# Three token groups instead of two in a decoder layer step

**Trace summary.** The page is one execution under the profiler, slowest core; times in us unless marked ns, Lnnn a source line. Parts: engine busy times, 40 slices in busy tenths (PEclk is TensorE's granted clock), DMA queues, the critical chain, the costliest instruction groups (busy, mean ns, idle before and its releaser), DMA issues.

```text
span 1852.2 us, 20994 instructions
## 1 busy us (share of the span) xinstructions
PE 1626.7 (88%) x7330; PEld 938.0 (51%) x7330; DVE 1166.1 (63%) x3034; ACT 427.5 (23%) x861; POOL 1003.0 (54%) x1069
## 2 busy tenths in 40 slices
PE   8999998999888899999996997788776677888797
PEld 7888897876555465656662563123321111141134
DVE  1120226967687764776768665778887858776642
ACT  2330202224442122232211222111322111130122
POOL 0000003655565555655566766667777777776775
PEclk9999999999997799999998999999999999999999
DMA  7335634999999999999999999999999999999997
GB/s 297 137 117 221 230 114 190 369 413 411 395 400 413 414 384 411 412 412 409 411 410 386 380 411 413 408 408 409 408 409 409 409 410 393 409 405 375 408 409 288
DMA packets 173190, 672.22 MB, mean 363 GB/s; under 512 B 20727, under 2 KB 24439, under 8 KB 159262
## 3 DMA queue, kind: packets, MB, share of 16 engines
q0 software_dynamic: 151520, 546.94, 74.7%
q1 hardware_dynamic: 21422, 123.81, 17.2%
q10 hardware_dynamic: 144, 0.13, 0.0%
HBM read 663.40 MB, written 7.41 MB: 362 GB/s over the span
## 4 chain that ended last, share of the span: by engine, by line
PE 45%; DMA 23%; DVE 16%; POOL 9%; issue 5%; ACT 2%; SPq 0%; ACTq 0%; DVEq 0%; POOLq 0%
PE PJ L1762 17%; DMA at<-in_u_tab,idx 12%; DMA at<-in_v_tab,idxV 10%; PE PJ L1635 8%; PE Y L1810 6%; DVE at L1496 6%; PE PJ L1619 5%; POOL at L787 4%; POOL at L769 4%; PE PJ L1646 2%; DVE at L1363 1%; PE PJ L1721 1%; PE PJ L1658 1%; PE PJ L1712 1%; PE PJ L1728 0%
## 5 line engine op out<-in xcount | busy, mean ns | idle before, releaser
L769 POOL DMA_INDIRECT at<-in_u_tab,idx x512 | 484.5, 946 | 557.0 <-DVEq L1381 300.8
L1496 DVE CUSTOM_DVE_ANT_0 at<-at,XD 128x1024 f32<-128x1024 f32 x512 | 615.4, 1215 | 221.1 <-DMA at<-in_u_tab,idx 209.8
L1810 PE MATMUL Y<-at,at 128*32 128x512 f32 x1920 | 563.5, 636 | 126.9 <-DMA at<-in_v_tab,idxV 123.1
L787 POOL DMA_INDIRECT at<-in_v_tab,idxV x512 | 487.7, 953 | 262.6 <-issue 133.9
L1762 PE MATMUL PJ<-at,at 128*128 128x264 f32 (+2 forms) x1920 | 411.7, 373 | 10.3 <-ACT at L947 4.3
L1762 PEld LDWEIGHTS PJ<-at,at 128*128 128x128 f32 x1920 | 344.6, 192 | 83.1 <-issue 21.3
L1810 PEld LDWEIGHTS Y<-at,at 128*32 128x32 f32 x1920 | 118.7, 114 | 508.3 <-DMA at<-in_v_tab,idxV 284.7
L1635 PE MATMUL PJ<-at,at 128*128 128x256 f32 (+2 forms) x960 | 220.6, 388 | 4.8 <-DVE at L1338 2.6
L1635 PEld LDWEIGHTS PJ<-at,at 128*128 128x128 f32 (+2 forms) x960 | 166.7, 177 | 56.4 <-issue 11.9
L1619 PE MATMUL PJ<-at,at 128*128 128x256 f32 (+1 forms) x640 | 142.1, 380 | 0.0
L1619 PEld LDWEIGHTS PJ<-at,at 128*128 128x128 f32 (+1 forms) x640 | 107.2, 170 | 33.2 <-issue 6.6
(11 more groups left out here) (280 smaller groups left out, 1368.8 us busy)
## 6 DMA issues: line engine op xcount, KB each, us to landing
at<-in_w_blk SPq DMA_DIRECT2D x72, 1024.0 KB, 7.9
at<-in_w_q SPq DMA_DIRECT2D x16, 1024.0 KB, 9.0
at<-in_w_o SPq DMA_DIRECT2D x8, 1024.0 KB, 7.5
at<-in_u_tab,idx POOLq DMA_INDIRECT x512, 13.7
at<-in_v_tab,idxV POOLq DMA_INDIRECT x512, 12.1
at<-in_state SPq DMA_DIRECT2D x4, 1024.0 KB, 8.1
out_st_s<-at SPq DMA_DIRECT2D x4, 1024.0 KB, 8.7
at<-in_w_pg SPq DMA_DIRECT2D x2, 2048.0 KB, 13.2
```

What stands on the lines that cost most here:

```text
L769: pool.indirect_dma_start(ubuf[slot], None, u_tab, bass.IndirectOffsetOnAxis(rows_of, 0)).then_inc(u_in[slot], 16)
L787: pool.indirect_dma_start(vbuf[slot], None, v_tab, bass.IndirectOffsetOnAxis(rows_of, 0)).then_inc(v_in[slot], 16)
L1496: v.tensor_tensor_reduce(out=t, in0=t, in1=XD[:, :], scale=1.0, scalar=0.0, op0=ALU.mult, op1=ALU.add, accum_out=hraw[:, n % 2, k:k + 1]). ...
L1810: last = mm(Y[32 * c:32 * c + 32, s, :], wpadV[d // PAIR % 2][:, g, :], vbuf[slot][:, 512 * s:512 * s + 512], start=False, stop=final)
```

**Old kernel.**

- time, median of 3 runs: 1853.95 us (1850.29 to 1855.82)
- profiled execution: 1853.95 us, span 1852.2 us
- first gather (GpSimd, L769): at 303.07 us
- TensorE busy: 1626.7 us (88%)
- VectorE, ScalarE, GpSimd busy: 63%, 23%, 54%
- moved by DMA: 672.22 MB: 546.94 MB by the gathers' queue, 123.81 MB by the queue of the plain loads and stores
- moved before 300 us: 202, 188, 210 and 2 GB/s over 0-100, 100-200, 200-260, 260-300 us, so 51.7 MB
- matmuls of the second group's column products (264 columns): 896, 213.9 us
- sums of the v rows (L1810): 1920 matmuls, 563.5 us
- waits, the longest: GpSimd for the first indices 300.8 us; the sums' weight loads for gathered v rows 284.7 us; the dot products for gathered u rows 209.8 us

**Task.**

```python
def _layer(x, p, S0, ...):
    proj = x @ w_in                       # 1024 x 6160
    ua, va, q, k, v, r, gk_low, g_a, g_b = jnp.split(proj, splits, axis=-1)
    va_n = _layernorm(gelu(va), ln_v_g, ln_v_b)
    y_a = _chunk_spatial_gate(gelu(ua), va_n, w_s, b_s)        # chunks of 128 tokens
    o, S_new = _gla(qf, kf, vf, log_a, S0)                     # state runs on through the tokens
    y_b = silu(r) * norm(o)
    m = sigmoid(g_a) * (y_a @ w_br_a) + sigmoid(g_b) * (y_b @ w_br_b)
    x1 = _layernorm(ALPHA * x + m @ w_o, ln1_g, ln1_b)
    x2 = _layernorm(ALPHA * x1 + _peer(x1, ...), ln2_g, ln2_b)
    return x2 + (p @ w_pe) * sigmoid(x2 @ w_pg), S_new, va_n[:, L - c:]

def _peer(x, w_q, keys, u_tab, v_tab):                         # per token, 8 heads
    q = norm(x @ w_q); s = q @ keys
    idx, gate = top 16 of the sums of the two halves' top 16
    h = gelu(einsum('thkd,td->thk', u_tab[idx], x))
    return einsum('thk,thkd->td', gate * h, v_tab[idx])
```

**Patch.** The first phase holds tile 0 alone. Tile 1 becomes a group of its own, laid over the slots from step -1 to step 5, and the group of tiles 2, 3 and the samples is laid over the slots from step 5 to step 13. Each of the three groups reads the weights. The buffers of the blocks loaded ahead, the separate half of the branch product for tile 1, and two extra u buffers of steps 1 to 4 are dropped.

```diff
-TILES = ((0, 1), (2, 3, NT))
-NG = (256, 256 + S)
+TILES = ((0,), (1,), (2, 3, NT))
+LAST = len(TILES) - 1
+NG = (128, 128, 256 + S)
+SECOND_BY, THIRD_FROM = (5, 2), (5, 3)
...
+def single(g):
+    q, r, gb = columns(g, "q"), columns(g, "r"), columns(g, "gb")
+    v = [natural(g, "v", i) for i in range(4)]
+    att, o, kv, ot = ([("job", g, name, i, g) for i in range(2)] for name in ("att", "o", "kv", "ot"))
+    out = [("job", g, "low", 0)] if g == 0 else []
+    out += q[:2] + [("job", g, "decay", h) for h in range(H)] + [("soft", g)] + q[2:] + [("scan", g)] + columns(g, "k")
+    out += v[0] + [("decays", g)] + v[1] + v[2] + v[3]
+    out += [att[0], r[0], r[1], o[0], kv[0], r[2], att[1], r[3], r[4], o[1], kv[1], r[5], r[6], ("rms", g), r[7]]
+    gb = gb[4:] + gb[:4]
+    out += gb[:2] + ot + gb[2:] + columns(g, "brb")
+    if g:
+        out += spread_norm("normv", g)
+    for i in range(4):
+        out += natural(g, "va", i)
+    out += weave(columns(g, "ua"), [("vln", g, part) for part in range(2)])
+    out += weave(columns(g, "ga"), [("job", g, "z", half, g) for half in range(2)])
+    return out + (weave(columns(g, "bra"), spread_norm("norm1", g)) if g else columns(g, "bra"))
...
-    behind = spread_over(wq[3:PH] + turn(0, "t1", 1) + wq[PH:] + mixers(1) + close + wq2[:1], (-1, 7), (13, 6))
-    behind.update(spread_over(wq2[1:], (13, 10), (15, 15)))
+    behind = spread_over(wq[0][5:] + mixers(1) + wo[1] + x1[1] + turn(1, "t1", 1) + wq[1], (-1, 2), SECOND_BY)
+    for table in (spread_over(mixers(LAST) + close + wq2[:1], THIRD_FROM, (13, 6)), spread_over(wq2[1:], (13, 10), (15, 15))):
+        for at, events in table.items():
+            behind[at] = behind.get(at, []) + events
...
-HELD_BLOCKS = [("wo", i, half) for i in range(2) for half in range(2)] + [("wq", 0, 0), ("wq", 0, 1), ("wq", 1, 0), ("wq", 3, 1)]
...
-STREAM = stream_of(0) + stream_of(1)
+STREAM = [b for g in range(len(TILES)) for b in stream_of(g)]
...
-EARLY_FROM, EARLY_TO = u_number(1, 3), u_number(5, 0)
-EARLY = [UB + 2, UB + 3]
```

More of the change, by code:

```diff
@@ L61, in group @@
 def group(j):
-    return 0 if j < 2 else 1
+    return min(j, LAST)
 def rows(j):
@@ L78, in local, with span @@
     return slice(128 * (j % 2), 128 * (j % 2) + 128) if j < NT else slice(256, CW)
+def span(g):
+    return local(g) if g < LAST else slice(0, CW)
 def columns(g, name):
@@ L88, in natural @@
     return [("job", g, name, i, j) for j in TILES[g]]
[L91 to L98, removed]
 def weave(a, b):
@@ L109, in weave, with spread_norm @@
     return out
-def spread_norm(name):
-    return [("job", 1, name, i, c) for i in range(2) for c in range(2)]
+def spread_norm(name, g=LAST):
+    return [("job", g, name, i, c) for i in range(2) for c in range(2)]
+def single(g):
[15 more added lines that the diff above has]
+    return out + (weave(columns(g, "bra"), spread_norm("norm1", g)) if g else columns(g, "bra"))
 def mixers(g):
+    if g < LAST:
+        return single(g)
     j0, j1 = TILES[g][:2]
@@ L122, in mixers @@
     v = [natural(g, "v", i) for i in range(4)]
[L123 to L128, removed]
+    out = q + columns(g, "k") + low + [("scaled",)] + v[0] + decay + [("soft", g)] + v[1] + [("scan", g)] + v[2] + [("decays", j0)]
+    out += v[3] + [("decays", j1), ("decays", NT)]
     r = columns(g, "r")
@@ L134, in mixers @@
     gb = gb[4:] + gb[:4]
[L135 to L150, removed]
+    out += ot[j0] + [("job", g, "sk", 0, NT)] + gb[:1] + ot[j1]
+    for h in range(H):
+        out += [("head", h)] + [("job", g, "outer", h, pair) for pair in range(4)] + [("query", h)]
+        out += gb[2 * h + 1:min(2 * h + 2, 7)] + [("job", g, "os", h, NT)] + gb[2 * h + 2:min(2 * h + 3, 7)]
+    va = [natural(g, "va", i) for i in range(4)]
+    out += [("rms", NT)] + gb[7:] + va[0] + ot[NT] + va[1] + va[2] + va[3]
+    out += columns(g, "brb") + spread_norm("normv")
     vln = [("vln", j, part) for j in TILES[g] for part in range(2)]
-    out += weave(ua, vln)
+    out += weave(columns(g, "ua"), vln)
     out += weave(columns(g, "ga"), [("job", g, "z", half, j) for j in TILES[g] for half in range(2)])
-    out += weave(columns(g, "bra"), spread_norm("norm1")) if g else branch(0)
-    return out
+    return out + weave(columns(g, "bra"), spread_norm("norm1"))
 def out_rows(g):
@@ L171, in cost @@
         return 3.5
-    if e[0] == "job" and late(e):
-        return 2.2
+    if e[0] == "job" and e[1] < LAST and e[2] in ("q", "k", "r", "gb", "ua", "ga", "bra", "brb"):
+        return 2.0
     if e[0] == "job":
@@ L197, in rest @@
 def rest(j):
-    return turn(1, "t2", j) + [("job", 1, w, s, j) for s in range(4) for w in ("pg", "pe")]
+    return turn(LAST, "t2", j) + [("job", LAST, w, s, j) for s in range(4) for w in ("pg", "pe")]
 def choice(j, h):
@@ L240, in finish_part @@
 def finish_part(c):
-    return [("mix", c), ("job", 1, "part turn", c), ("job", 1, "part gate", c), ("gate", c)]
+    return [("mix", c), ("job", LAST, "part turn", c), ("job", LAST, "part gate", c), ("gate", c)]
 def closing(c, i):
@@ L259, in plan @@
     x1 = [[("x1", j, part) for part in range(2)] for j in range(NT + 1)]
[L260 to L268, removed]
-    behind = spread_over(wq[3:PH] + turn(0, "t1", 1) + wq[PH:] + mixers(1) + close + wq2[:1], (-1, 7), (13, 6))
-    behind.update(spread_over(wq2[1:], (13, 10), (15, 15)))
+    wo = [[("job", j, "wo", i, j) for i in range(4)] for j in range(LAST)]
+    wq = [[("job", j, "wq", i, j) for i in range(PH)] for j in range(LAST)]
+    first, second = choice(0, 0), choice(0, 1)
+    out = mixers(0) + wo[0][:2] + [("first stats",)] + wo[0][2:] + x1[0] + [("row copy", 0), ("job", 1, "low", 0)] + turn(0, "t1", 0)
+    out += wq[0][:1] + first[:2] + wq[0][1:2] + first[2:4] + second[:2] + wq[0][2:3] + first[4:5] + second[2:3] + wq[0][3:4]
+    out += first[5:] + second[3:4] + wq[0][4:5] + second[4:6]
+    close = out_rows(LAST) + [e for j in TILES[LAST] for e in x1[j]]
+    close += [e for j in TILES[LAST] for e in turn(LAST, "t1", j)]
+    wq2 = queries(LAST)
+    behind = spread_over(wq[0][5:] + mixers(1) + wo[1] + x1[1] + turn(1, "t1", 1) + wq[1], (-1, 2), SECOND_BY)
+    for table in (spread_over(mixers(LAST) + close + wq2[:1], THIRD_FROM, (13, 6)), spread_over(wq2[1:], (13, 10), (15, 15))):
+        for at, events in table.items():
+            behind[at] = behind.get(at, []) + events
     behind.setdefault((END, 10), []).append(("order", NT - 1))
@@ L276, in plan @@
         for e in events:
-            if e[:3] == ("job", 1, "wo"):
+            if e[0] == "job" and e[1] and e[2] == "wo":
                 takes.setdefault(divmod(TOPK * n + k + 1, TOPK), []).append(("take", e))
@@ L286, in plan @@
                 behind.setdefault(divmod(TOPK * at[0] + at[1] + 3 + k, TOPK), []).append(("take", e))
-    taken = [[("take", e)] for e in wo[1]] + [[e] for e in x1[1]]
-    for k, events in zip((2, 3, 5, 6, 8, 10), taken):
-        behind[-1, k] = events + behind.get((-1, k), [])
     choices = choices_at()
@@ L297, in plan @@
             if n == SAMPLE_SUMS_AT and k in (6, 7, 14, 15):
-                out.append(("job", 1, "ssum", k % 2, k // 8))
+                out.append(("job", LAST, "ssum", k % 2, k // 8))
             if n == SAMPLE_SUMS_AT + 1 and k in (5, 7):
@@ L324, in plan @@
             if sample_at(n, k + 1) is not None:
-                out += [("job", 1, "row", sample_at(n, k + 1), s) for s in range(2)]
+                out += [("job", LAST, "row", sample_at(n, k + 1), s) for s in range(2)]
             out += choices.get((n, k), [])
@@ L333 @@
 ON_DVE = ("kv", "ot", "outer", "brb", "z", "bra", "wo", "pe", "row", "ssum")
-ACT_DONE = {e: n + 1 for n, e in enumerate(e for e in JOB if e[2] not in ON_DVE or late(e))}
-DVE_DONE = {e: n + 1 for n, e in enumerate(e for e in JOB if e[2] in ON_DVE and not late(e))}
+ACT_DONE = {e: n + 1 for n, e in enumerate(e for e in JOB if e[2] not in ON_DVE)}
+DVE_DONE = {e: n + 1 for n, e in enumerate(e for e in JOB if e[2] in ON_DVE)}
 JOB_AT = list(JOB)
@@ L341 @@
 FIRST = 32 - S
-HELD_BLOCKS = [("wo", i, half) for i in range(2) for half in range(2)] + [("wq", 0, 0), ("wq", 0, 1), ("wq", 1, 0), ("wq", 3, 1)]
-HELD_FROM = {("job", 0, "va", i, 1): i for i in range(4)}
-HELD_FROM.update({("job", 0, "ua", 3, 1): 4, ("job", 0, "ga", 3, 1): 5, ("job", 0, "z", 1, 1): 6, ("job", 0, "bra", 3, 3): 7})
 def stream_of(g):
-    names = ("q", "k", "v", "r", "gb", "va", "brb", "ua", "ga", "bra") if g else ("q", "k", "v", "r", "gb", "brb", "va", "ua", "ga", "bra")
+    names = ("q", "k", "v", "r", "gb", "va", "brb", "ua", "ga", "bra") if g == LAST else ("q", "k", "v", "r", "gb", "brb", "va", "ua", "ga", "bra")
     order = [(name, 2 if name in ("q", "k") else 4) for name in names]
     out = [(g, name, i) for name, n in order for i in ((2, 3, 0, 1) if name == "gb" else range(n))]
-    if g:
-        out += [(g, "wo", i, half) for i in range(2) for half in range(2)]
```

(135 more changed lines are left out.)

42 lines of the change are left out of this document (11 added, 31 removed).

**Outcome.** Run time went up by 3.8%.

The kernel after took 1925.8 us (median of 4 runs, 1921.31 to 1927.91) against 1854.05 us before: a ratio of 1.0384, 95% interval [1.0366, 1.0402], 72 us slower. The profiled execution took 1921.31 us, its span is 1919.5 us.

The account below looks back on a forecast made before the run. TensorE was taken to bound the kernel until the first gather at 303 us, the queues afterwards. The queues alone gave 1852 + 123 + 7 - 108 = 1874 us, TensorE 20 to 50 us more: 1900 us, range 1866 to 1942.

Parts of the forecast that it names:

- the queues' time at 1874 us: Whole kernel, queues alone: 1852 + 123 + 7 - 108 = 1874 us.
- 20 to 50 us for TensorE: Third group's stretch: its products lie over eight head steps instead of 14, so TensorE bounds it, costing 20 to 50 us.
- The first phase gets shorter by 108 us: Up to the first gather: half the first phase's columns go, so it comes at about 195 us instead of 303.
- the terms added up to 118: First phase, TensorE work removed: 80 us of column products, 28 us of value products, perhaps 10 us of smaller attention products.
- the 5 to 15 allowed for new waits: First phase: one tile hides less of the scan, two normalisations and table loads, adding 5 to 15 us of waits.
- A third reading of the weights costs 123 us: Stretch the queues bound: 96 blocks become 144, 50.3 MB more, 123 us at 409 GB/s.
- The 7 us: Stretch the queues bound: some 7 us more because the first phase carries a few blocks less.
- 520 us of TensorE's work with 465 us of transfers: Third group's stretch: estimated TensorE work against transfers, from which TensorE was taken to bound it.
- The other side: Whole kernel: first gather by 165 us and third group under its transfers give 1843 us; chance of faster 0.07.
- 17.6 us a head step: Third group's head steps: the sums take about 17.6 us a step of TensorE beside the group's products.

**Why the prediction was right on the whole, and where its terms were off.**

The outcome was forecast: slower, at 1900 us within 1866 to 1942; measured were 1925.8 us. The forecast put the queues' time at 1874 us (an earlier start against more bytes) and added 20 to 50 us for TensorE. The first came out 14 us lower, the second larger than its upper end. So the number was closer than its terms, by luck: the two errors have opposite signs.

The main cause of the loss: the change trades an idle queue in the first phase for more bytes in the stretch that the queue bounds, which comes out about even, and then makes TensorE the limit between 610 and 1100 us. From the runs an estimate can be made of the time without that limit: 1854 + 121 (48 more blocks read in the kernel before, nothing else) - 115 (the first gather at 188.42 instead of 303.07 us) = 1860 us. The other 66 us are lost behind that. With half of the third group's column products left out and all transfers kept, the kernel took 1876.43 us, so at least 49 us of them are TensorE's work in that stretch.

- *The first phase gets shorter by 108 us, by halved column and value products.* It was 115 us. The pace of the 128-column form, read off 256 matmuls of the branch product, held for 896 of them (0.117 us each against 0.115). TensorE's busy time up to the first gather fell from 294 to 174 us, 120 us, where the terms added up to 118; the time in which it did not work grew from 9 to 14.5 us, the low end of the 5 to 15 allowed for new waits.
- *A third reading of the weights costs 123 us at the queues' pace, and 7 us more since the first phase carries fewer blocks.* Measured alone the reading cost 121 us. The 7 us did not come about: the first phase moved 289 GB/s x 186 us = 53.8 MB, and before 173 x 303 = 52.4 MB. The queues' sum therefore was 1860 us and not 1874. Between 186 and 610 us the queues moved 408 GB/s at a DMA share of 1.01. That is 4% below what the Trainium skill states in "HBM Reference", section Specifications (TRN2): a core that streams alone gets more than its share of the memory, about 425 GB/s, and is bounded by its 16 DMA engines.
- *TensorE bounds the third group's stretch and costs 20 to 50 us more.* The mechanism was right and the term was mis-sized: 66 us remain by the estimate above. Four runs show the mechanism. Half of the third group's column products left out: 49 us less. 35.7 MB of its weights left out: 9 us less, although a full queue needs 87 us for them. Half of tile 1's column products left out: nothing (1923.79 us). Tile 1's weights cut by 35.7 MB: 54 us less. So the queues limit the stretch up to about 610 us and TensorE the one up to 1100 us. The term compared 520 us of TensorE's work with 465 us of transfers, as if the stretch lasted as long as the longer of the two. By the trace TensorE was busy for 456 us between 610 and 1100 us, and what the queues moved there would take them 490 x 346/408 = 415 us when full. That difference, 41 us, lies within the term; the other 34 us of the stretch, in which TensorE stood idle, had no place in it. No run took this idle time away, so that it made the term too small is read from the trace and not shown.
- *The other side, a first gather by 165 us and a third group under its transfers, 1843 us.* Neither came about. Even with the third group eased by half of its column products the kernel stayed at 1.0126 of the time before.

The place of the border between the second and the third group matters: with the border moved from step 5 to step 3, nothing else, the kernel took 1887.46 us.

Busy TensorE time would not have named the limit. Between 610 and 1100 us, where TensorE was the limit, its matmuls were busy for 456 of 490 us, 93%; in the kernel before they were busy for 397 of 430 us between 610 and 1040 us, 92%, and there the queues were full. The Trainium skill warns in "Perfetto Trace Analysis", section Identifying the Most-Contended Engine, that the busy share of matmuls is a poor measure of how close TensorE is to its limit, and names the share of weight loads as one of the better ones. The trace agrees with the first. The second did not separate the stretches of the kernel after either: the weight loads were busy for 265 of 424 us up to 610 us, 63%, where the queues were the limit, and for 312 of 490 us behind it, 64%. It was the runs with work or bytes taken away that told them apart.

Open: what holds the last 16 us (1876 - 1860) with half of the third group's column products left out. In that run, between 610 and 1052 us, TensorE was busy for 380 of 442 us and the queues moved 382 GB/s. The transposes behind the third group's layer norm still waited 18 us there for VectorE and ScalarE, as with all the products in place; whether that is what remains, or the rest of TensorE's work, bunched in some slots, was not tried.

**What to carry to other kernels.**

When a second pass over shared weights fills an idle stretch of the queue, price its bytes where they will really be moved: here an earlier start of 115 us was paid for with 121 us of extra reading. Then look at the stretch into which the displaced work is pressed. Here it lasted 490 us, longer than either TensorE's busy time (456 us) or its transfers at the pace of full queues (415 us); spreading the third group's work over ten head steps instead of eight gave back 38 us.

**What was not expected of the hardware.**

The queues moved 289 GB/s during the first phase, most of it weight blocks through a ring of four buffers, and TensorE waited for the blocks for 3.8 us only.

The busy time of the sums of v rows grew where they waited for rows. Between 610 and 1100 us of the kernel after, where no sum waited for rows, they took 62.4 / 480 = 0.13 us a record; in the kernel before, between 330 and 1120 us, with 20.6 us of waits for rows, 171.9 / 912 = 0.19 us; with the mean of one record nearly the same, 629 and 641 ns, successive ones overlapped less:

```profile
L1765 PE MATMUL Y<-at,at 128*32 128x512 f32 x480 | 62.4, 629 | 0.0
```

```profile
L1810 PE MATMUL Y<-at,at 128*32 128x512 f32 x912 | 171.9, 641 | 20.6 <-DMA at<-in_v_tab,idxV 20.6
```

That the waiting is the cause was not tried alone. The prediction had charged the sums with 17.6 us a head step, their busy time over the whole kernel before divided by its 32 steps (563.5 / 32). At 60 records a step the 0.13 us come to 7.8 us, so the 17.6 us were no floor of TensorE's time.
